# First norm of a hybrid encoder block computed feature-major, with u made from x times weight

### Which function is being tuned?

```python
# x (4, 2048, 2048) float32; 16 meta tokens are put ahead of each sequence
h = rms_norm(h_stream, g_mix_pre)          # x * rsqrt(mean(x*x) + 1e-6) * g
proj = h @ w_in                            # (B, L, 8192)
u_s, x_c, b_c, c_c, gl_s, gl_c = jnp.split(proj, splits, axis=-1)   # u_s: 1024 columns
y_s = s5_bidirectional(u_s, ...)           # needs u of every token, in both directions
y_s = gelu(y_s); y_s = (y_s * sigmoid(y_s @ w_glu + b_glu)) @ w_s_up
y_c = (b_c * dwconv3(c_c * x_c)) @ w_c_up
merged = sigmoid(gl_s + gb_s) * y_s + sigmoid(gl_c + gb_c) * y_c
h_stream = h_stream + rms_norm(merged @ w_o, g_mix_post)
h = rms_norm(h_stream, g_ffn_pre)
gate, up = jnp.split(h @ w_ffn_in, 2, axis=-1)
return (h_stream + rms_norm((silu(gate) * up) @ w_ffn_out, g_ffn_post))[:, 16:]
```

### Which lines change?

The host gives x feature-major as well, in 8 blocks of 256 tokens (block 3 has 289, with the edge tokens), each in 4 pieces of 512 features. ScalarE squares the pieces; GpSimd adds the four squares; VectorE folds the four groups of features in the sum; one fp32 matmul with a tile of ones sums over the partitions, so that every partition has the sum of each token. ScalarE takes the root and VectorE the reciprocal (rn). For blocks 0, 3, 4, 5, 6, 7 (RAW) ScalarE writes x times gain in bf16 (xg16), the products of u are taken from it, and VectorE multiplies their result by rn as it reads PSUM. For blocks 1 and 2 u is taken from hT. VectorE writes hT (x times gain times rn) for the own blocks 0 to 3. The transposes, the gain broadcast by matmul and the copies out of PSUM are gone. The products of u are 256 columns wide (288 in block 3), with four PSUM banks where there were two. The weights of blocks 0 and 1 of u are loaded at once, the other six after the last piece of x block 0. The TURNS strings are new for all engines, and a few buffers and waits of the tables of stage P are moved.

```diff
-TILES = [("own", t) for t in range(6)] + [("edge", 0)] + [("own", t) for t in range(6, 8)] + [("far", t) for t in range(8)]
-UGROUPS = ((3, "own", 0, 4), (5, "own", 4, 2), (8, "own", 6, 2), (12, "far", 0, 4), (16, "far", 4, 4))
+OWN, EDGE, NBLK = 4, 3, 8
+WIDTH = [289 if b == EDGE else 256 for b in range(NBLK)]
+RAW = (0, 3, 4, 5, 6, 7)
+RAW_AT = {b: n % 2 for n, b in enumerate(RAW)}
+SLOTS = 8
+U_USES = ([(0, m) for m in range(4)] + [(1, m) for m in range(4)] + [(b, m) for m in (4, 5) for b in (0, 1)]
+          + [(b, m) for m in (6, 7) for b in (0, 1)] + [(b, m) for b in range(2, NBLK) for m in range(8)])
+U_BANKS = 4
...
-        self.xseq = din("xseq", [NROW, D])
+        self.xown = din("xown", [NTOK, D])
+        self.xT = din("xT", [28, 128, 1024])
+        self.xE = din("xE", [4, 128, 4 * WIDTH[EDGE]])
...
-def pe_norm(k):
...
-def act_norm(k):
...
-def dve_norm(k):
...
+def pe_n(k):
     e, pN, vN = k.nc.tensor, k.sig("pN"), k.sig("vN")
+    e.wait_ge(vN.sem, vN.of("ones"))
+    for b in range(NBLK):
+        e.wait_ge(vN.sem, vN.of("sum", b))
+        if b >= 2:
+            e.wait_ge(k.sig("aR").sem, k.sig("aR").of("sd", b - 2))
+        e.matmul(k.ps[6 + b % 2][:, 0:WIDTH[b]], lhsT=k.ones[:], rhs=k.acc[:, 0:WIDTH[b]], start=True, stop=True).then_inc(pN.up("ss", b), 1)
+        yield
+def act_n(k):
+    e, aN, pN, gN = k.nc.scalar, k.sig("aN"), k.sig("pN"), k.sig("gN")
+    e.wait_ge(k.sig("vN").sem, k.sig("vN").of("one"))
...
+    e.wait_ge(k.sig("d_g16").sem, k.sig("d_g16").of(0))
+    for b in range(NBLK):
+        w = WIDTH[b]
+        for i in range(4):
+            xb = k.xb[(4 * b + i) % SLOTS]
+            x_landed(k, e, b, i)
+            if b == 0:
+                raw_rows(k, e, b, i)
+                yield
+            if i == 0:
+                if b:
+                    e.wait_ge(pN.sem, pN.of("ss", b - 1))
+                dst = k.acc
+            else:
+                if i == 3:
+                    e.wait_ge(gN.sem, gN.of("add", b, 1))
+                elif b:
+                    e.wait_ge(gN.sem, gN.of("add", b - 1, i if i == 2 else 3))
+                dst = k.sqs[i % 2]
+            e.activation(out=dst[:, 0:4 * w], in_=xb[:, 0:4 * w], func=AF.Square, scale=1.0).then_inc(aN.up("sq", b, i), 1)
+            yield
+def raw_rows(k, e, b, i):
+    w, n = WIDTH[b], min(WIDTH[b], 288)
+    for q in range(4):
+        e.activation(out=k.xg16[RAW_AT[b]][:, 4 * i + q, 0:n], in_=k.xb[(4 * b + i) % SLOTS][:, w * q:w * q + n], func=AF.Copy,
+                     scale=k.g16[:, 4 * i + q:4 * i + q + 1]).then_inc(k.sig("aX%d" % (b > 0)).up("xg", b, i), 1)
+def act_x(k):
+    e = k.nc.scalar
+    for b in RAW[1:]:
+        if b > EDGE:
+            e.wait_ge(k.sig("pU").sem, k.sig("pU").of(RAW[RAW.index(b) - 2], 7))
+        for i in range(4):
+            x_landed(k, e, b, i)
+            raw_rows(k, e, b, i)
+            yield
+def act_r(k):
+    e, aR, pN = k.nc.scalar, k.sig("aR"), k.sig("pN")
+    for b in range(NBLK):
+        e.wait_ge(pN.sem, pN.of("ss", b))
+        if b >= 3:
+            if b - 2 < OWN:
+                e.wait_ge(k.sig("vH").sem, k.sig("vH").of("h", b - 2, 3))
+            if b - 2 in RAW:
+                e.wait_ge(k.sig("vU").sem, k.sig("vU").of("ev", b - 2, 7))
+            if b - 2 == EDGE:
+                e.wait_ge(k.sig("vN").sem, k.sig("vN").of("halo"))
+        e.activation(out=k.rn[rn_of(b)][:, 0:WIDTH[b]], in_=k.ps[6 + b % 2][:, 0:WIDTH[b]], func=AF.Sqrt, bias=1e-6,
+                     scale=1.0 / D).then_inc(aR.up("sd", b), 1)
+        yield
+def dve_n(k):
+    e, vN = k.nc.vector, k.sig("vN")
+    e.memset(k.ones[:], 1.0).then_inc(vN.up("ones"), 1)
+    yield
+    for b in range(NBLK):
+        w, acc, rn = WIDTH[b], k.acc, k.rn[rn_of(b)]
+        if b == EDGE:
+            for i in range(4):
+                x_landed(k, e, b, i)
+                e.tensor_copy(out=k.hx[0][:, 4 * i:4 * i + 4, :], in_=mk(k.xb[(4 * b + i) % SLOTS][:], [[w, 4], [17, 2]], off=271)).then_inc(vN.up("hx", i), 1)
+                yield
+        e.wait_ge(k.sig("gN").sem, k.sig("gN").of("add", b, 3))
+        e.tensor_tensor(out=acc[:, 0:2 * w], in0=acc[:, 0:2 * w], in1=acc[:, 2 * w:4 * w], op=ALU.add).then_inc(vN.up("half", b), 1)
+        e.wait_ge(vN.sem, vN.of("half", b))
+        e.tensor_tensor(out=acc[:, 0:w], in0=acc[:, 0:w], in1=acc[:, w:2 * w], op=ALU.add).then_inc(vN.up("sum", b), 1)
+        yield
+        e.wait_ge(k.sig("aR").sem, k.sig("aR").of("sd", b))
+        e.reciprocal(out=rn[:, 0:w], in_=rn[:, 0:w]).then_inc(vN.up("rn", b), 1)
+        yield
+        if b == EDGE:
+            e.wait_ge(vN.sem, vN.of("rn", b))
+            e.tensor_tensor(out=k.hx[1][:], in0=k.hx[0][:], in1=mk(k.g16[:], [[1, 16], [0, 2]]), op=ALU.mult).then_inc(vN.up("hxg"), 1)
+            e.wait_ge(vN.sem, vN.of("hxg"))
+            e.tensor_tensor(out=k.hT[:, :, 1024:1026], in0=k.hx[1][:], in1=mk(rn[:], [[0, 16], [17, 2]], off=271), op=ALU.mult).then_inc(vN.up("halo"), 1)
+            yield
+def dve_h(k):
+    e, vH, vN = k.nc.vector, k.sig("vH"), k.sig("vN")
+    for b in range(OWN):
+        e.wait_ge(vN.sem, vN.of("rn", b))
+        for q in range(16):
+            xb = k.xb[(4 * b + q // 4) % SLOTS]
+            e.scalar_tensor_tensor(out=k.hT[:, q, 256 * b:256 * b + 256], in0=xb[:, WIDTH[b] * (q % 4):WIDTH[b] * (q % 4) + 256], scalar=k.g16[:, q:q + 1],
+                                   in1=k.rn[rn_of(b)][:, 0:256], op0=ALU.mult, op1=ALU.mult).then_inc(vH.up("h", b, q // 4), 1)
+            if q % 2:
+                yield
...
 def pe_u(k):
+    e, pU, aN, vH = k.nc.tensor, k.sig("pU"), k.sig("aN"), k.sig("vH")
+    for n, (b, m) in enumerate(U_USES):
+        pb = k.ps[2 + n % U_BANKS]
+        w = min(WIDTH[b], 288)
+        if n >= U_BANKS:
+            e.wait_ge(*u_taken(k, n - U_BANKS))
+        if b == 0:
+            e.wait_ge(k.sig("d_wus%d" % m).sem, k.sig("d_wus%d" % m).of(m))
+        for q in range(16):
+            if m == 0 and q % 4 == 0:
+                if b in RAW:
+                    e.wait_ge(k.sig("aX%d" % (b > 0)).sem, k.sig("aX%d" % (b > 0)).of("xg", b, q // 4))
+                else:
+                    e.wait_ge(vH.sem, vH.of("h", b, q // 4))
+            src = k.xg16[RAW_AT[b]][:, q, 0:w] if b in RAW else k.hT[:, q, 256 * b:256 * b + 256]
+            ins = e.matmul(pb[:, 0:w], lhsT=k.wus[:, m, q, :], rhs=src, start=q == 0, stop=q == 15)
+            if m == 0 and q % 4 == 3 and q < 15:
+                yield
+        ins.then_inc(pU.up(b, m), 1)
+        yield
...
+def dve_u(k):
+    e, vU, pU, vN = k.nc.vector, k.sig("vU"), k.sig("pU"), k.sig("vN")
+    def side(far, m):
+        src = mk(k.uedge[:, m, :], [[1, 8], [8, 2]], off=16 * far)
+        dst = mk(k.ubuf[:, m, :, :], [[130, 8], [1, 2]], off=128 * far)
+        e.tensor_copy(out=dst, in_=src).then_inc(vU.up("side", far, m), 1)
+    for n, (b, m) in enumerate(U_USES):
+        if b not in RAW:
             continue
+        pb, rn = k.ps[2 + n % U_BANKS], k.rn[rn_of(b)]
+        e.wait_ge(vN.sem, vN.of("rn", b))
+        e.wait_ge(pU.sem, pU.of(b, m))
+        if b == OWN:
+            e.wait_ge(k.sig("d_uo0%d" % m).sem, k.sig("d_uo0%d" % m).of(m))
+        if b == EDGE:
+            e.tensor_tensor(out=k.uedge[:, m, :], in0=pb[:, 256:288], in1=rn[:, 256:288], op=ALU.mult).then_inc(vU.up("edge", m), 1)
+        two = lambda v: v.rearrange("p (j n) -> p j n", j=2)
+        e.tensor_tensor(out=u_place(k, b, m), in0=two(pb[:, 0:256]), in1=two(rn[:, 0:256]), op=ALU.mult).then_inc(vU.up("ev", b, m), 1)
+        if b == EDGE:
+            e.wait_ge(vU.sem, vU.of("edge", m))
+            side(0, m)
+        if b == OWN:
+            side(1, m)
...
 def sp_n(k):
+    e, aN, vN, vH = k.nc.sync, k.sig("aN"), k.sig("vN"), k.sig("vH")
+    e.dma_start(out=k.g16[:], in_=k.g16_d).then_inc(k.sig("d_g16").landing(0), 16)
+    for n in range(4 * NBLK):
+        b, i = n // 4, n % 4
+        if n >= SLOTS:
+            b0, i0 = (n - SLOTS) // 4, i
+            e.wait_ge(aN.sem, aN.of("sq", b0, i0))
+            if b0 in RAW:
+                e.wait_ge(k.sig("aX%d" % (b0 > 0)).sem, k.sig("aX%d" % (b0 > 0)).of("xg", b0, i0))
+            if b0 < OWN:
+                e.wait_ge(vH.sem, vH.of("h", b0, i0))
+            if b0 == EDGE:
+                e.wait_ge(vN.sem, vN.of("hx", i0))
+        src = k.xE[i] if b == EDGE else k.xT[n - 4 * (b > EDGE)]
+        e.dma_start(out=k.xb[n % SLOTS][:, 0:4 * WIDTH[b]], in_=src).then_inc(k.sig("d_x%d" % (n % SLOTS)).landing(b, i), 16)
+            e.dma_start(out=k.cb[:], in_=k.cb_d).then_inc(k.sig("d_cb").landing(0), 16)
...
+def pool_w(k):
+    e = k.nc.gpsimd
+    for m in range(8):
+        if m == 2:
+            x_landed(k, e, 0, 3)
+        e.dma_start(out=flat(k.wus[:, m, :, :]), in_=k.w_in[m]).then_inc(k.sig("d_wus%d" % m).landing(m), 16)
+        yield
 def pool_n(k):
+    e, gN, aN = k.nc.gpsimd, k.sig("gN"), k.sig("aN")
+    for b in range(NBLK):
+        w = 4 * WIDTH[b]
```

(156 more changed lines are left out.)

171 lines of the change are left out of this document (30 added, 141 removed), and 39 rows, old and new, of the table TURNS.

### What did one profiled run look like?

One profiled execution on the slowest core, in us unless ns is written; L12 is line 12 of the kernel. 1 busy time (PEld: TensorE's weight loads), 2 busy tenths in 40 slices (PEclk: granted clock), 3 DMA queues, 4 the chain that ended last, 5 costly groups with the idle time before them and its releaser, 6 DMA issues.

```text
span 1859.3 us, 26360 instructions; the slowest of 8 cores (1823.0 to 1859.3 us)
## 1 busy us (share of the span) xinstructions
PE 1788.9 (96%) x9888; PEld 860.9 (46%) x9888; DVE 685.1 (37%) x825; ACT 508.6 (27%) x938; POOL 119.7 (6%) x262
## 2 busy tenths in 40 slices
PE   5898999999999999999999999999999999999998
PEld 3553455544444444444444444444444444444443
DVE  4663478998888403432830111011101100101024
ACT  4833566557565212012520000000000000101010
POOL 1000000000000001100010001000000000000000
PEclk9987889999999999999999999999999999999999
DMA  9624345547766897993983546554646432343457
GB/s 233 203 92 85 80 71 82 79 70 130 137 122 120 165 189 134 219 227 70 261 184 62 86 68 105 85 99 82 108 68 118 73 57 60 67 90 63 94 129 236
DMA packets 89243, 218.61 MB, mean 118 GB/s; under 512 B 34400, under 2 KB 35040, under 8 KB 83840
## 3 DMA queue, kind: packets, MB, share of 16 engines
q0 software_dynamic: 31744, 121.71, 40.6%
q1 hardware_dynamic: 54208, 90.06, 16.6%
q10 hardware_dynamic: 3168, 5.15, 0.7%
HBM read 302.28 MB, written 36.24 MB: 182 GB/s over the span
## 4 chain that ended last, share of the span: by engine, by line
PE 85%; ACT 4%; DMA 4%; issue 2%; DVE 2%; SPq 2%; ACTq 0%; DVEq 0%; POOL 0%; POOLq 0%
PE ps L1460 32%; PE ps L997 18%; PE ps L1467 16%; PE ps L430 6%; PE ps L1292 4%; PE ps L1193 3%; SPq L1671 2%; PE ps L1187 1%; PE ps L1159 1%; DMA xin<-xseq 1%; DMA xr<-xseq 1%; DMA wf<-w_ffn_in 1%; PE ps L810 1%; ACT xs L290 1%; DVE xs L343 1%
## 5 line engine op out<-in xcount | busy, mean ns | idle before, releaser
L1460 PE MATMUL ps<-hN,wf 128*128 128x512 bf16 x2816 | 608.3, 379 | 2.3 <-DMA wf<-w_ffn_in 2.3
L1460 PEld LDWEIGHTS ps<-hN,wf 128*128 128x128 bf16 x2816 | 275.4, 98 | 334.3 <-issue 2.7
L997 PE MATMUL ps<-hT,wr 128*128 128x512 bf16 (+1 forms) x1920 | 389.8, 359 | 9.1 <-ACT keep L1059 7.9
L1467 PE MATMUL ps<-wfo,agr 128*128 128x512 bf16 x1408 | 304.1, 379 | 0.0
L997 PEld LDWEIGHTS ps<-hT,wr 128*128 128x128 bf16 x1920 | 184.1, 99 | 187.4 <-issue 24.7
L1543 DVE TENSOR_TENSOR agr<-ps,sgt 128x512 bf16<-128x512 f32 x88 | 60.8, 691 | 539.1 <-PE ps L1460 533.4
L1467 PEld LDWEIGHTS ps<-wfo,agr 128*128 128x128 bf16 x1408 | 137.8, 98 | 166.1
L1510 ACT ACTIVATE sgt<-ps 128x512 f32<-128x512 f32 x88 | 52.4, 597 | 539.0 <-PE ps L1460 538.9
L1292 PE MATMUL ps<-wo,mgd 128*128 128x512 bf16 x512 | 111.6, 379 | 0.3 <-DVE mgd L1261 0.3
L1552 DVE TENSOR_TENSOR facc<-ps,gp2a 128x512 f32<-128x512 f32 x24 | 16.6, 692 | 212.2 <-ACT sqj L1519 212.2
L1519 ACT ACTIVATE sqj<-ps 128x512 bf16<-128x512 f32 x32 | 19.1, 596 | 264.1 <-PE ps L1467 264.1
(11 more groups left out here) (199 smaller groups left out, 1365.5 us busy)
## 6 DMA issues: line engine op xcount, KB each, us to landing
wf<-w_ffn_in POOLq DMA_DIRECT2D x88, 512.0 KB, 5.1
wr<-w_in POOLq DMA_DIRECT2D x52, 512.0 KB, 7.1
wfo<-w_ffn_out POOLq DMA_DIRECT2D x16, 1408.0 KB, 10.5
xin<-xseq SPq DMA_DIRECT2D x15, 1024.0 KB, 7.3
yc_d<-keep SPq DMA_DIRECT2D x32, 256.0 KB, 4.3
yr<-yc_d SPq DMA_DIRECT2D x32, 256.0 KB, 9.6
wo<-w_o POOLq DMA_DIRECT2D x16, 512.0 KB, 16.7
xr<-xseq SPq DMA_DIRECT2D x16, 512.0 KB, 8.8
```

Of the source, the lines that this page charges most:

```text
L997: ins = e.matmul(d_bank(k, name)[:, 0:hi - lo], lhsT=w[:, q, :], rhs=src[:, q, lo:hi], start=q == 0, stop=q == nk - 1)
L1460: ins = e.matmul(k.ps[n % 6][:], lhsT=w[:, q, :], rhs=k.hN[:, q, 512 * blk:512 * blk + 512], start=q == 0, stop=q == 15)
L1467: ins = e.matmul(k.ps[t][:], lhsT=k.agr[:, 11 * kc + q, 128 * t:128 * t + 128], rhs=k.wfo[kc][:, q, :], start=kc == 0 and q == 0, stop=kc ...
```

### What were the times without the change?

| | before |
|---|---|
| median of 3 runs | 1860.85 us (1840.56 to 1883.23) |
| the profiled execution | 1860.37 us, span 1859.3 us on the slowest core |
| spans of the 8 cores | 1823.0 to 1859.3 us |
| mean granted TensorE clock of the cores | 0.977 to 0.994 |
| TensorE busy (PE) | 1788.9 us, 96% |
| VectorE busy (DVE) | 685.1 us, 37% |
| ScalarE busy (ACT) | 508.6 us, 27% |
| GpSimd busy (POOL) | 119.7 us, 6% |
| DMA | 218.61 MB, mean 118 GB/s |

### What happened to the run time?

The kernel now needs 1.8% more time.

The changed kernel took 1878.7 us (median of 4 runs, 1873.75 to 1881.7) beside 1853.0 us for the kernel before: ratio 1.0179, 95% interval 1.0133 to 1.0224. The ratios leave out executions in which one die ran slow (of the kernel before the one of 1883.23 us here), so they are a little larger than the quotients of the medians. The changed kernel is slower both times, by 1 to 2%. The first figure has more in it, because TensorE's granted clock then stood at 0.81 on four of the eight cores from about 139 to 279 us; in the kernel before it was at 0.81 for a time on two.

What follows compares the result with a forecast made beforehand. The prediction took TensorE to bound the kernel, busy 1788.9 of 1859.3 us. Net 21 us less TensorE work plus 15 us less idle time made 36 us, so 1860.85 - 36 gave 1825 us, range 1793 to 1853 us.

Steps and rivals of the forecast that it cites:

- The work removed: Before stage D, transposes and gain matmuls leave TensorE, 26.5 us; eight fp32 sums add 5 us; net about 21 us.
- The narrow products of u: On TensorE, 256 wide products take 127 ns and 512 wide ones 272 ns each, so narrow tiles lose nothing.
- the idle time: TensorE's 33 us of waiting before the transposes and the gain: half expected to go, 15 us.
- The helper named as the tightest: ScalarE, per raw block: 16 scaled copies and four squares, 12.4 us, just fit beside 13.7 us of TensorE products.
- The warning: Strongest slower case: ScalarE's copies and slow GpSimd additions pace blocks at 18 us instead of 14; kernel takes 1875 us.
- the 36 us: Total gain forecast for the kernel: 21 us of TensorE work plus 15 us of idle time.
- the loads bind until 46 us as before: At the start, loads of weights and first blocks still bind until 46 us, so only half the idle time goes.
- TensorE binds the rest: After 232 us TensorE is still the binding engine, so what is won early stays won.
- Two rivals: Set with the experiments: lam's late load (1850 to 1860 us if the cause) and tables between norms (1855 to 1865 us).

Runs made afterwards that it cites:

- the later runs: The changed kernel, unaltered, run again with the follow-up experiments beside the kernel before: 1857.05 us against 1842.0 us, ratio 1.0104.

### Why was the prediction wrong?

**What was forecast.** 1825 us, 36 us less: TensorE's work down by 21 us, and half of its 33 us of idle time gone. The changed kernel took 1878.7 us, out of the range of 1793 to 1853 us and on the other side.

**The work removed was sized right, near enough.** 256 transposes and 16 gain matmuls, 24.6 and 1.9 us of TensorE, are gone. The eight fp32 sums, each two passes in the trace, were put at 5 us and took 7.5 (6.5 for the 256 wide, 1.0 for block 3). Net 19 us, not 21. The narrow products of u cost nothing extra by their width, as forecast: a group of 16 starts 1.75 us after the one before it (109 ns each), in the run of groups from 90 to 94 us.

**The step that failed is the idle time.** It was forecast to fall by 15 us, and it rose by some 25. Until 116 us TensorE sat idle for 30.8 us on the slowest core of the kernel before and for 66.1 us in the changed one. Up to the first product of the D stage, on the cores whose clock was not held down, it was idle for 40.4 to 42.0 us before and for 64.7 to 68.3 us in the later runs of the changed kernel: 12 us more until 46 us, 21 us more from there to 116 us, 8 to 9 us less after that. The prediction had no term for what waiting does to the work itself. TensorE's busy time up to that point fell from 146.2 to 150.1 us to 135.8 to 139.1, by some 10 us and not by 19: the products of u have the same columns and took 129.6 to 132.5 us in place of 121.7 to 124.4, while the mean clock from 46 to 116 us was 0.72 in place of 0.95 to 1.00. So 10 us saved stand against 25 us more of waiting, 15 us on balance. The first product of D starts at 201.4 to 205.6 us in place of 186.8 to 192.0 (first runs of the kernel before), and in the later runs the kernel is 15 us slower (1857.05 against 1842.0).

**The main cause is the 24 additions of squares on GpSimd.** Each takes 2.38 us, and while one ran, VectorE did not get through an operation that reads two SBUF operands, nor a copy or tensor_scalar within SBUF: such operations of 0.2 us took 1.9 to 2.4. With the additions left out (and nothing else) the D stage starts at 180.2 to 181.2 us, 23 us earlier, and four runs with an undisturbed clock took 1831.8 to 1834.1 us, 23 to 25 us under the changed kernel; the other six, with the clock held down on some cores, took 1854.0 to 1858.8 us. Most of it is the blocking: until 116 us none of VectorE's sums stood waiting for the additions of its block, on any core, but VectorE was busy for 65.4 us from 46 to 116 us with the additions and for 50.3 without (core 1). The 64 operations that write hT took 700 ns on average beside the additions and 478 without them, 14 us in all; three table operations of 0.2 us took 1.9 to 2.4 us; two of the halo took 1.4 and 2.4 us in place of 0.2. That is some 24 us taken from VectorE until 116 us, an estimate summed from these rows. With the additions kept, but VectorE's sums no longer waiting for them, the D stage started at 196.2 to 199.2 us, 5 to 6 us earlier; a part of their latency, before ScalarE's fourth square, was still in, so how the rest divides between blocking and latency is not shown exactly. With the additions of blocks 0 to 4 moved to VectorE the kernel took 1854.99 us, as the changed one, and VectorE's busy time until 116 us was 75.4 us against 78.4: GpSimd held VectorE for about as long as VectorE needed for the sums. The GPSIMD Engine Reference of the Trainium skill, section "Engine selection", puts GpSimd at about twice VectorE's time for a two-input operation; the traces agree, 2.38 us against 1.22 us for 1024 columns.

**The helper named as the tightest was the wrong one.** The prediction priced ScalarE, 16 scaled copies and four squares per block, and found that they just fit. They fitted: ScalarE was busy 35.7 of 70 us from 46 to 116 us. VectorE was never added up. Its hT, reciprocals (1.75 us for 256 columns), folds, readout of u and tables, stretched by the blocking, kept it busy for 66.3 of these 70 us, and the same engine stands in the norm of every block.

**The warning was half right.** The strongest way to a slower time was put at 1875 us, with slow additions and ScalarE's copies pacing the blocks at 18 us. The norms of blocks 2, 3 and 4 did come 18.5 to 26.2 us apart (reciprocals at 55.0, 81.2, 100.7 and 119.2 us), but VectorE paced them. That 1875 us lies near the 1878.7 measured is luck: the mechanism was another, and the same kernel took 1857.05 us in the later runs, with the clock not held at 0.81. A price for the additions alone, 2.38 us each, would not have shown the cause either; it takes what they do to VectorE.

**Even without the additions the 36 us were not there.** The D stage then starts 6 to 12 us earlier than in the kernel before, and the undisturbed runs end some 9 us earlier (1831.8 to 1834.1 against 1842). TensorE was still idle for 49.0 us until 116 us: it stood 12.0 us for the first block of weights, 16.6 us for the folded squares, 7.3 us for ScalarE's copies and 7.0 us for hT. A second step of the prediction failed here, that the loads bind until 46 us as before. Until then TensorE was idle for 19 to 21 us in the kernel before, for 31 to 33 us in the changed one and for 32 to 33 us without the additions. In the kernel before its first work, the gain, started at 5.1 us; in the changed one it stood still until the first weights had landed at 12 us. No run tried another order of these loads.

**What stays.** What was lost before the D stage was lost at the end too, 15 us at both places; that TensorE binds the rest was right. Two rivals were tried and won nothing. VectorE had waited 29 us for the small table lam; with lam loaded first the kernel took 1856.87 us, but VectorE then waited 23.4 us for ScalarE's first table step, so this wait was moved and not taken out. In the run with the additions on VectorE block 0's fold stood ahead of that wait: the first sum came 9.5 us earlier, at 25.0 us, and the second as before. With the tables put after the norms, hT of block 2 came 9.6 us earlier and the kernel took 1861.12 us.

### What carries over to other kernels?

Before work goes to GpSimd, add up what VectorE does in the same stretch on SBUF operands: such operations waited for whole GpSimd instructions, and here additions of 2.38 us on GpSimd cost VectorE about as much as making them itself. When a stage is rebuilt, add up every helper engine per block and not only the one whose new work is largest, and look at which one each norm has to pass. When a load is moved ahead of a long wait (29 us for lam), look whether the engine that waited starts earlier or waits for the next thing (23.4 us for ScalarE). Price the work that stays, too: after long waits the same products took 8 us more, at a lower clock.
